# A gather queue re-ordered: V rows of an expert layer fetched in fours instead of one by one

## The diff under test

At the beat of a four's last row, GpSimd now issues the four V rows one after another; U rows keep their beats, so that four (later five or six) U rows come between two fours. What each fetch waits for, and the buffers, are as they were.

```diff
@@ -1504,8 +1504,9 @@
                 for r in range(ROWS):
                     if DOT_AT[r] == n:
                         fetch_u(r)
-                if n >= LAG:
-                    fetch_v(n - LAG)
+                if n >= LAG and (n - LAG) % Q == Q - 1:
+                    for r in range(n - LAG - Q + 1, n - LAG + 1):
+                        fetch_v(r)
```

## The program it belongs to

```python
idx = jnp.take_along_axis(cand_idx, pos, axis=-1).reshape(T, PEER_HEADS * PEER_TOPK)
gate = jax.nn.softmax(best, axis=-1).reshape(T, PEER_HEADS * PEER_TOPK)
u_g = jnp.take(u_tab, idx, axis=0)
v_g = jnp.take(v_tab, idx, axis=0)
act = jax.nn.gelu(jnp.einsum('ted,td->te', u_g, xb).astype(jnp.float32)) * gate
return jnp.einsum('te,ted->td', act.astype(xb.dtype), v_g)
```

## The kernel as it stood

| what | before |
|---|---|
| time, median of 3 runs | 3171.2 us (3168.43 to 3173.67) |
| profiled execution | 3171.84 us |
| its span in the profile | 3170.1 us |
| busy: TensorE / VectorE / GpSimd / ScalarE | 2897.4 / 1639.8 / 1532.1 / 568.0 us |
| indirect (software) DMA queue | 671.17 MB, 55.7% of 16 engines' span |
| TensorE's share of the chain that ended last | 63% |

### Its profile

One profiled execution on the slowest core, in us unless ns is written; L12 is line 12 of the kernel. 1 busy time (PEld: TensorE's weight loads), 2 busy tenths in 40 slices (PEclk: granted clock), 3 DMA queues, 4 the chain that ended last, 5 costly groups with the idle time before them and its releaser, 6 DMA issues.

```text
span 3170.1 us, 30256 instructions
## 1 busy us (share of the span) xinstructions
PE 2897.4 (91%) x10618; PEld 1454.9 (46%) x10618; DVE 1639.8 (52%) x3896; ACT 568.0 (18%) x1211; POOL 1532.1 (48%) x1335
## 2 busy tenths in 40 slices
PE   6999989578899989956799999999999999999995
PEld 4656647333334445534344444444444444444441
DVE  5331125774787747796365644444655544444431
ACT  4111123010104657655000000000000000000000
POOL 2112113264565544555555655555555555554643
PEclk9999999789999999978899999999999999999998
DMA  4332264397999999999999999999999999999986
GB/s 149 110 106 72 91 219 129 129 369 268 350 379 350 393 372 377 365 332 374 400 358 379 382 389 354 382 391 377 388 385 388 376 381 358 384 355 395 397 319 227
DMA packets 341662, 1006.58 MB, mean 318 GB/s; under 512 B 32295, under 2 KB 110887, under 8 KB 338952
## 3 DMA queue, kind: packets, MB, share of 16 engines
q0 software_dynamic: 184320, 671.17, 55.7%
q1 hardware_dynamic: 155464, 308.32, 27.8%
q10 hardware_dynamic: 1728, 25.17, 1.9%
HBM read 958.13 MB, written 46.40 MB: 317 GB/s over the span
## 4 chain that ended last, share of the span: by engine, by line
PE 63%; DMA 10%; DVE 3%; ACT 1%; issue 1%; POOL 1%; SPq 1%; DVEq 0%; POOLq 0%; ACTq 0%
PE job_ps L1591 20%; PE wide_ps L1575 19%; PE v_ps L1617 9%; DMA v_rows<-in_peer_v,row_t 6%; PE job_ps L657 4%; PE wide_ps L657 4%; PE gate_ps L657 2%; PE wide_ps L1563 1%; DMA hand<-tmp_gates 1%; DMA arena<-in_peer_v 1%; DMA tmp_gates<-arena 1%; PE job_ps L1563 1%; ACT arena L1693 1%; POOL u_row L1488 1%; PE gate_ps L1563 1%
## 5 line engine op out<-in xcount | busy, mean ns | idle before, releaser
L1498 POOL DMA_INDIRECT v_rows<-in_peer_v,row_t x640 | 691.7, 1081 | 806.1 <-PE v_ps L1617 604.9
L1488 POOL DMA_INDIRECT u_row<-in_peer_u,row_u x640 | 718.9, 1123 | 325.4 <-issue 181.4
L1831 DVE CUSTOM_DVE_ANT_0 u_row<-u_row,x_tile 128x1024 f32<-128x1024 f32 x640 | 772.9, 1218 | 140.3 <-DMA u_row<-in_peer_u,row_u 138.8
L1591 PE MATMUL job_ps<-arena 128*128 128x512 f32 x1536 | 689.9, 597 | 1.6 <-DMA arena<-in_peer_v 1.5
L1575 PE MATMUL wide_ps<-hand,arena 128*128 128x384 f32 x2048 | 688.5, 490 | 0.0
L1575 PEld LDWEIGHTS wide_ps<-hand,arena 128*128 128x128 f32 x2048 | 384.8, 190 | 318.4 <-issue 80.3
L1591 PEld LDWEIGHTS job_ps<-arena 128*128 128x128 f32 x1536 | 287.3, 190 | 368.2 <-issue 337.4
L1617 PE MATMUL v_ps<-v_rows,diag 128*32 128x512 f32 x2560 | 375.7, 615 | 64.4 <-DMA v_rows<-in_peer_v,row_t 64.3
L1873 DVE TENSOR_TENSOR arena<-arena,job_ps 128x512 f32<-128x512 f32 x192 | 131.7, 686 | 473.9 <-PE job_ps L1591 473.6
L927 POOL TENSOR_TENSOR exact<-arena,exact 128x1024 fp32r<-128x1024 f32 x48 | 116.7, 2436 | 436.3 <-ACT exact L669 436.3
L1723 ACT ACTIVATE hand<-wide_ps 128x384 f32<-128x384 f32 x128 | 62.8, 491 | 1415.6 <-PE wide_ps L1575 1404.6
(11 more groups left out here) (289 smaller groups left out, 2449.3 us busy)
## 6 DMA issues: line engine op xcount, KB each, us to landing
arena<-in_peer_ut SPq DMA_DIRECT2D x128, 512.0 KB, 11.8
arena<-in_peer_v SPq DMA_DIRECT2D x128, 512.0 KB, 10.5
hand<-tmp_gates SPq DMA_DIRECT2D x32, 768.0 KB, 24.6
tmp_gates<-arena ACTq DMA_DIRECT2D x10, 2048.0 KB, 11.2
arena<-in_w_in SPq DMA_DIRECT2D x32, 512.0 KB, 3.7
hand<-in_w_in SPq DMA_DIRECT2D x32, 512.0 KB, 6.7
x_tile<-tmp_xn SPq DMA_DIRECT2D x80, 128.0 KB, 9.6
u_row<-in_peer_u,row_u POOLq DMA_INDIRECT x640, 10.1
```

Of the source, the lines that this page charges most:

```text
L1488: pool.indirect_dma_start(u_row[n % NU][:], None, dram["peer_u"], bass.IndirectOffsetOnAxis(row_u[g % 2][:, e:e + 1], 0)).then_inc(u_in[n ...
L1498: pool.indirect_dma_start(v_row[n % NV], None, dram["peer_v"], bass.IndirectOffsetOnAxis(row_t[g % 3][:, t:t + 1], 0)).then_inc(v_in[n % N ...
L1591: last = pe.matmul(job_ps[q % 2][:], actd[g % 2][:, jj, d * P:(d + 1) * P], vw[j % NO][:, half * 512:(half + 1) * 512], start=jj == 0, sto ...
L1831: dve.tensor_tensor_reduce(out=u_row[n % NU][:], in0=u_row[n % NU][:], in1=xb[h_ % 2][:], scale=1.0, scalar=0.0, op0=ALU.mult, op1=ALU.add ...
```

## Timing with the edit

Change in run time: +0.63%.

With V rows in fours the kernel takes 3186.19 us (median of 8 runs, 3181.28 to 3193.32) against 3169.73 us for the kernel before in the same comparison. The ratio is 1.0063, with a 95% interval of 1.0043 to 1.0083: slower by about 16 to 20 us. The profiled execution took 3185.34 us, its span is 3183.6 us, and the mean granted TensorE clock is 0.966 (0.963 before), so the clock is not the reason.

The account below looks back on a forecast made before the run. TensorE was taken as the bound, with idle time mainly before 1900 us. The late stage at 0 us and earlier stalls and gains nearly cancelling at +1 us gave 3172 us, range 3152 to 3200 eight times in ten.

Parts of the forecast that it names:

- likeliest case: Whole kernel: 3172 us, with 0.40 chance of within 0.2%, 0.29 of faster and 0.31 of slower.
- the upper end: Before 1900 us, stalls on dots push fourth V rows into TensorE's waits ten times by 3 us: 3200 us.
- What bounds the kernel: TensorE, busy 597.20 of 600 us from 1900 us on, 515.80 from 1300 to 1900; idle time mainly before 1900 us.
- The late stage, after 1900 us: Fourth V row keeps its queue place; GpSimd sits 4.60 us before such a row, so the order costs 0 us.
- The stalls on dots: Before 1900 us, about ten GpSimd stalls before U rows: +10 to +30 us at most, nearly cancelled to +1 us.
- What a stall costs: Up to three V rows wait behind the stall, delaying the fourth by up to three 1.08 us issues, about 3 us.
- The gain from earlier U rows: U rows up to three issues sooner after waits for TensorE; some dots end sooner, stalls shrink: -10 to -20 us at most.

## Afterwards

### Why the forecast was off in its likeliest case

The main cause of the 16.5 us: with V rows in fours, four U fetches follow each other on GpSimd, the third and fourth run out of the six U buffers and wait for VectorE's dots (314.8 us in place of 131.8), and all four V rows stand behind that wait and reach TensorE late. TensorE lost 26.2 us more on the V rows in the profile (19.8 busy, 6.4 idle). That the buffers are the reason is shown by changing their number under both orders (for eight, the table of weights was cut in both, with part of the weighting left out): fours cost 61 us more than single rows with five U buffers, 16.5 us with six and 4.6 us with eight, where the wait for dots had fallen to 35.6 us. TensorE's extra time on V rows after 1560 us was 58.8, 23.1 and 4.5 us.

The measured 3186.19 us lies inside the forecast's 3152 to 3200 us, but partly by luck: the upper end was ten V rows late by 3 us each before 1900 us, and the likeliest case, 3172 us, had losses and gains that nearly cancel and nothing after 1900 us.

- **What bounds the kernel: right in part.** The forecast had TensorE as the limit, with idle time to win or lose mainly before 1900 us. TensorE is the limit; but in the profiled pair 23.1 of the 26.2 us lie after 1560 us, where TensorE had been 99% busy, and 18.0 after 1900 us. An engine that is full has no idle time to win, yet it can be made to wait.
- **The late stage, after 1900 us, was set at 0 us: this step failed.** The argument was that the fourth V row keeps its place and that GpSimd has slack there, as it stood 4.60 us before one such row. The place was kept, the slack was not: from 1900 to 3100 us GpSimd's waits for dots rose from 57.6 us (19 times) to 166.4 us (59), and its waits for TensorE before V rows fell from 294.4 to 206.7 us. TensorE lost 18.0 us more on V rows after 1900 us. One slack of 4.60 us was read as that of the stage.
- **The stalls on dots: right mechanism, wrong count.** The forecast saw that V rows would now wait behind a stalled U row. It counted about ten such stalls before 1900 us as if their number were given, and let an expected gain from earlier U rows cancel them, for +1 us. The kernel before has 25 there by its trace, and the kernel after 56; over the whole run they went from 44 to 115. The change makes the stalls itself. U row n waits for dot n - 6, so with four U rows in a burst the third waits for the first dot of the burst before, the fourth for the second. Adding up GpSimd's waits for dots in front of the 640 U fetches by place in the burst, from the trace, gives 7.8, 30.6, 112.8 and 163.6 us for the first to the fourth (15.0, 22.1, 53.4 and 41.2 us for the same rows before). With eight buffers the fourth needs only the last dot of the burst before the previous one, and the stalls are gone.
- **What a stall costs: right in kind and, on average, in size.** The forecast had up to three issues, about 3 us. If each four is sorted by what GpSimd waited for most since the last V row of the four before (waits over 0.4 us, added up), the fours sorted to dots went from 17 to 41. The time that TensorE lost on them, counted as the idle time in front plus what the sixteen matmuls took beyond 1.92 us, went from 26.5 to 73.4 us, 1.6 and 1.8 us for each. Over all fours it went from 134.0 to 160.5 us, so the others, fewer by 24, lost 20.4 us less; part of the shift between the two groups is only that. Single fours cost more: one lost 5.8 us inside its matmuls alone. Its V rows were issued up to 2850.06 us, its matmuls begun at 2856.27 and over at 2863.98 us.
- **The gain from earlier U rows: smaller than it was let be.** The forecast set a gain of 10 to 20 us at most against the stalls, and let it nearly cancel them. VectorE's wait for U rows fell from 138.8 to 118.0 us, and in the profiled pair TensorE was 6.3 us ahead at about 1625 us; that the one made the other is not shown, and by the end it was 13.7 us behind.
- **Why the dot is late.** VectorE was only 51% busy over the run. In one stretch, at 2840 us, it stood 8.81 us before a sum of dense results because TensorE had not finished them, and the dot waited behind in VectorE's list. So this stall runs in a circle: TensorE's dense work, VectorE's sum, the dot, the U buffer, the V rows, and TensorE again. It is not the only way: during the 221.8 us of waits for dots after 1560 us VectorE ran dots for 86.7 us, stood before such sums for 77.6 us and waited for ScalarE for 25.4 us, by the trace.

Two readings of the profile mattered. The wait hid in busy time: the group of V matmuls grew by 19.8 us with its 2560 matmuls unchanged and 615 or 616 ns for each, so they overlapped less. The Trainium skill, page "Trainium Kernel Development and Optimization", section "Performance Expectations", calls matmul busy time a bad metric for how close a kernel is to roofline because matmuls are pipelined; this trace agrees that it misleads, with 375.7 us against 395.5 us for the same work. And a late row costs more than its wait, since four narrow matmuls otherwise run side by side: sixteen of about 600 ns each take 1.92 us together when all rows are there. The Trainium skill, page "TensorE: Matmul & The Clock Gate", section "Part 3: Packing small matmuls — row/col tiling", describes this overlap of tiles; the 1.92 us, for sixteen that would take some 9.6 us one by one, agree with it.

What stays open: where the last 4.6 us with eight buffers come from; between the means of twelve runs of each lie 4.9 us, 1 to 9 us with 95% confidence. Also open is whether the stalls would cost anything if V rows did not stand behind them. After 1560 us they did not in the changed kernel, where TensorE waited for V rows (25.8 us) and dense rows (0.4 us) alone; before 1560 us it was not settled. With the fours issued three beats earlier, ahead of the burst of U rows, the waits for dots fell to 28.2 us, and the kernel, at 3203.5 us, lost time in another way (VectorE waited 771.3 us for U rows).

### What to carry to other kernels

When two streams share one in-order queue, grouping one stream also groups the other: count the other stream's burst against its buffers (four against six, with a dependence on the burst before, was too many; with eight it was not). Do not take the stalls of the old order as given, since the order makes them, and do not read the slack of one wait as that of a stage. Moving a stream ahead in the queue can trade which consumer starves: V rows earlier gave TensorE its rows, and took VectorE's.

### What the runs showed of the hardware that was not expected

A fetch of V rows that comes late for one column group is paid in matmul "busy" time as well as in idle time: one four took 7.7 us in place of 1.92, with 1.80 us of it shown as idle within it. And one U buffer fewer cost about as much as the new order of V rows (1.0069 and 1.0063 times the kernel before): with V rows one by one, five, six and eight U buffers gave 3187.05, 3169.73 and 3158.62 us (the last with part of the weighting left out, and each beside its own runs of the kernel before), though VectorE, which empties them, is half idle.
